# Expert blocks that add into running sums: gather, add on VectorE and scatter in each block of a mixture-of-experts stage

**Profile.** How to read it: one execution, slowest core, us unless ns; L and a number is a source line. 1 busy time by engine, 2 the same in 40 slices (tenths; PEclk the granted TensorE clock), 3 DMA queues, 4 the chain that set the end, 5 groups by cost and what they waited for, 6 DMA issues and landing times. The chain is left out here.

```text
span 1973.9 us, 32692 instructions
## 1 busy us (share of the span) xinstructions
PE 1889.3 (96%) x11545; PEld 1566.6 (79%) x11545; DVE 1412.8 (72%) x1951; ACT 1180.0 (60%) x1900; POOL 324.2 (16%) x388
## 2 busy tenths in 40 slices
PE   8989999998999899999999999989999999999995
PEld 6878888887887667778888888878888888888882
DVE  5347766767999688877311345459999999999975
ACT  6452567427898598654322433336877778777764
POOL 0120012210000121111000000011333332333310
PEclk9999999999999999999999999999999999999997
DMA  6493234677665542243333423347999999999998
GB/s 208 155 323 124 102 123 150 203 256 219 199 201 175 207 142 64 94 143 139 108 127 138 154 86 118 126 163 280 390 388 392 394 385 385 385 391 391 401 372 326
DMA packets 182615, 450.41 MB, mean 228 GB/s; under 512 B 21024, under 2 KB 104352, under 8 KB 156640
## 3 DMA queue, kind: packets, MB, share of 16 engines
q1 hardware_dynamic: 149392, 345.39, 48.4%
q0 software_dynamic: 33104, 103.45, 14.2%
HBM read 363.83 MB, written 98.57 MB: 234 GB/s over the span
## 5 line engine op out<-in xcount | busy, mean ns | idle before, releaser
L115 PE MATMUL cross_ot_ps<-w_w_high,cross_o_high 128*128 128x512 f32 x528 | 211.8, 401 | 0.1
L117 PE MATMUL cross_ot_ps<-w_w_high,cross_o_low 128*128 128x512 f32 x528 | 206.4, 391 | 0.0
L3091 DVE TENSOR_TENSOR cross_low_up<-cross_raw_up,w_w_high 128x2048 fp32r<-128x2048 f32 x66 | 148.2, 2288 | 20.5 <-ACT w_w_high L2844 20.4
L3091 DVE TENSOR_TENSOR w_w_low<-cross_raw_gate,w_w_high 128x2048 fp32r<-128x2048 f32 x68 | 152.8, 2287 | 0.0
L3091 DVE TENSOR_TENSOR cross_low_down<-cross_raw_down,w_w_low 128x2048 fp32r<-128x2048 f32 x64 | 143.4, 2281 | 0.0
L2844 ACT ACTIVATE w_w_high<-cross_raw_gate 128x2048 fp32r<-128x2048 f32 x68 | 126.2, 1907 | 0.0
L2844 ACT ACTIVATE w_w_high<-cross_raw_up 128x2048 fp32r<-128x2048 f32 x66 | 122.5, 1906 | 0.3 <-issue 0.3
L2844 ACT ACTIVATE w_w_low<-cross_raw_down 128x2048 fp32r<-128x2048 f32 x64 | 118.9, 1910 | 0.0
L117 PEld LDWEIGHTS cross_ot_ps<-w_w_high,cross_o_low 128*128 128x128 f32 x528 | 99.1, 188 | 21.5
L115 PEld LDWEIGHTS cross_ot_ps<-w_w_high,cross_o_high 128*128 128x128 f32 x528 | 99.2, 188 | 18.9 <-issue 0.3
L116 PE MATMUL cross_ot_ps<-cross_low_up,cross_o_high 128*128 128x512 f32 x264 | 102.9, 390 | 0.0
(11 more groups left out here) (552 smaller groups left out, 5383.2 us busy)
## 6 DMA issues: line engine op xcount, KB each, us to landing
cross_raw_gate<-in_w_gate_dram SPq DMA_DIRECT2D x66, 1024.0 KB, 8.6
cross_raw_up<-in_w_up_dram SPq DMA_DIRECT2D x66, 1024.0 KB, 9.0
cross_raw_down<-in_w_down_dram SPq DMA_DIRECT2D x64, 1024.0 KB, 9.8
front_pair_raw<-in_w_in_dram SPq DMA_DIRECT2D x9, 1024.0 KB, 7.1
cross_y_kept<-y_rows SPq DMA_DIRECT2D x16, 512.0 KB, 9.7
front_raw<-in_w_in_dram SPq DMA_DIRECT2D x10, 512.0 KB, 5.3
k_t<-front_staged POOLq DMA_DIRECT2D x20, 256.0 KB, 2.6
lf_t<-front_staged_lf POOLq DMA_DIRECT2D x20, 256.0 KB, 3.4
```

The lines of the kernel that those rows point to most:

```text
L115: pe.matmul(out, lhs[0], rhs[0], start=first, stop=False)
L117: return pe.matmul(out, lhs[1], rhs[0], start=False, stop=last)
L3091: dve.tensor_tensor(w_low[s][:, cols], raw[s][:, cols], w_high[s][:, cols].bitcast(F32), ALU.subtract).then_inc(w_low_done[s], 1)
```

**Timings so far.**

| | before |
|---|---|
| median of three runs | 1975.23 us |
| the profiled execution: its time, its span | 1975.6 us, 1973.9 us |
| TensorE busy over the span | 1889.3 us (96%) |
| 1500 to 1600 us: TensorE, VectorE, ScalarE busy | 100.00, 90.81, 76.77 us |
| same stretch: granted clock, DMA share, rate | 1.00, 1.00, 391 GB/s |
| VectorE reading 128x1024 from PSUM (x_low, L3111) | 1.23 us |
| ScalarE copy of y (L2890) | 1.03 us |
| end of the last matmul of the blocks to the end of the span | about 50 us |

**Computes.**

```python
# hier_moe(h): top-1 group of 4, top-2 experts of its 8; weight = group probability * softmax of the two
order = jnp.argsort(expert)                    # 2560 assignments, sorted by expert, padded per expert to 128 rows
xs = x_pad[slot_tok].reshape(nb, 128, D)
def run(inp):
    xb, e = inp
    return (jax.nn.silu(xb @ w_gate[e]) * (xb @ w_up[e])) @ w_down[e]      # 1024 -> 512 -> 1024
ys = lax.map(run, (xs, block_expert))
out = jnp.zeros((T + 1, D)).at[slot_tok].add(ys * slot_w[:, None])
# encoder_layer: x = x + out;   at the end: y = rms_norm(x, g_final)
```

**Change tried.** The rows of x2 in DRAM become running sums. For each block GpSimd waits until the scatter of the block before has landed, gathers the routing weight of each slot (from a small DRAM table `slot_weights` that the kernel now stores once) and the current sum row of each token. VectorE computes weight * result + sum straight from PSUM into y, in place of the copy by ScalarE, and GpSimd scatters y to `x2_rows`. The end loads ten tiles of x2 rows, without the results and without the products by diagonal matrices; squares and scaled outputs go to tiles of their own.

```diff
                 def scatter(n, final):
...
-                    pool.indirect_dma_start(out=y_rows, in_=y, in_offset=None,
+                    pool.indirect_dma_start(out=x2_rows, in_=y, in_offset=None,
                                             out_offset=bass.IndirectOffsetOnAxis(ap=at, axis=0),
...
+                def gather_sum(n, final):
+                    if isinstance(n, int):
...
+                    else:
+                        pool.wait_ge(y_stored, n * 16)
+                        wait_apart(pool)
+                        pool.tensor_copy(sum_token[:], token_i[:, ds(n, 1)]).then_inc(at_done, 1)
+                        pool.tensor_copy(weight_at[:], weight_i[:, ds(n, 1)]).then_inc(at_done, 1)
+                        pool.wait_ge(at_done, n * 2 + 2)
+                        wait_apart(pool)
+                        row_at, one_at = sum_token[:], weight_at[:]
+                    pool.indirect_dma_start(out=slot_weight[:], out_offset=None, in_=slot_weights,
+                                            in_offset=bass.IndirectOffsetOnAxis(ap=one_at, axis=0),
+                                            bounds_check=2 * T - 1, oob_is_err=False).then_inc(weight_in, 16)
+                    pool.indirect_dma_start(out=row_sum, out_offset=None, in_=x2_rows,
+                                            in_offset=bass.IndirectOffsetOnAxis(ap=row_at, axis=0),
+                                            bounds_check=T - 1, oob_is_err=False).then_inc(sum_in, 16)
...
-                last = skewed(pool, (3, gather), (0, scatter), done=(layout_done, over_slot_done))
+                last = skewed(pool, (3, gather), (0, scatter), (1, gather_sum), done=(layout_done, over_slot_done))
...
-                def copy_y(n, final):          # ScalarE
...
-                    act.activation(y, (xt_ps if final else y_ps)[:], ACT.Copy).then_inc(y_done, 1)
...
-                       (2, round_x), (2, round_gate_later), (0, copy_y))
+                       (2, round_x), (2, round_gate_later))
...
+                def add_y(n, final):           # VectorE, last part of its step
+                    if final:
+                        dve.wait_ge(w_used["gate"], ready(2 * n + 3))
+                    else:
+                        dve.wait_ge(w_used["down"], ready(2 * n + 1))
+                    dve.wait_ge(weight_in, n * 16 + 16)
+                    dve.wait_ge(sum_in, n * 16 + 16)
+                    dve.scalar_tensor_tensor(y, (xt_ps if final else y_ps)[:], slot_weight[:, 0:1], row_sum, ALU.mult,
+                                             ALU.add).then_inc(y_done, 1)
...
                 sp.wait_ge(y_stored, last * 16 + 16)
                 for t in range(NT):
-                    for c in range(2):
-                        sp.dma_start(y_of(t, c), y_rows[c * T + t * P:c * T + (t + 1) * P, :]).then_inc(y_in[t], 16)
+                    sp.dma_start(x2_kept[t], x2_rows[t * P:(t + 1) * P, :]).then_inc(y_in[t], 16)
```

More of the change, by code:

```diff
@@ L2444, in cross_and_experts @@
 def cross_and_experts(nc, tag, q_t, q_landed, q, kv_t, keys, prompt_keys_in, early_values, prompt_values_in, x1_rows, co_high, co_low, co_at, ident, eps, x2_rows, g_ffn, w_rg, b_rg, w_re, b_re,
-                      h_rows, w_gate, w_up, w_down, y_rows, g_final, outputs):
+                      h_rows, w_gate, w_up, w_down, slot_weights, g_final, outputs):
     NM = 2 * N_MEM
@@ L2460, in cross_and_experts @@
         v = m.sb("v", [P, NM // P, D])
-        diag_at = m.next_address()
         o_high, o_low = m.sb("o_high", [P, 2, KC, P], F32R), m.sb("o_low", [P, 2, KC, P], F32R)
-        diag = m.over("diag", diag_at, [P, NT // 2, 2, P])
         x2 = m.sb("x2", [P, 2, D])
@@ L2489, in cross_and_experts @@
         row_f, block_f, first_f = (m.sb(s, [P, NA]) for s in ("row_f", "block_f", "first_f"))
-        weight = m.sb("weight", [P, NT, 2])
+        weight, slot_weight = m.sb("weight", [P, 2, NT]), m.sb("slot_weight", [P, 1])
         slot_a, slot_b = m.sb("slot_a", [P, N_EXP]), m.sb("slot_b", [P, N_EXP])
@@ L2493, in cross_and_experts @@
         extra_i = m.sb("extra_i", [P, N_EXP], I32)
-        token_i, result_i = m.sb("token_i", [P, NB], I32), m.sb("result_i", [P, NB], I32)
+        token_i, weight_i = m.sb("token_i", [P, NB], I32), m.sb("weight_i", [P, NB], I32)
         expert_i, last_block = m.sb("expert_i", [P, NB], I32), m.sb("last_block", [P, 3], I32)
@@ L2499, in cross_and_experts @@
         top, total = m.sb("top", [P, 2, HEADS]), m.sb("total", [P, 2, HEADS])
-        token, result = m.sb("token", [P, 1], I32), m.sb("result", [P, 1], I32)
+        token, result, sum_token, weight_at = (m.sb(s, [P, 1], I32) for s in ("token", "result", "sum_token", "weight_at"))
         score_ps, pt_ps, ot_ps, out_ps = (m.ps(s, [P, D]) for s in ("score_ps", "pt_ps", "ot_ps", "out_ps"))
@@ L2517, in cross_and_experts @@
         rows_at, x_high, x_low = (lambda n, t=t: t[:, side(n)] for t in (xn, o_high, o_low))
-        y = x2[:, 0]
+        y, row_sum = x2[:, 0], x2[:, 1]
         flat_xt = xt[:].rearrange("p k t -> p (k t)")
@@ L2547, in cross_and_experts @@
              "count_ready", "slot_done", "layout_done", "over_done", "over_ready", "over_slot_done"))
-        half_nt_ready, half_nt_done, result_laid = m.sem("half_nt_ready"), m.sem("half_nt_done"), m.sem("result_laid")
+        half_nt_ready, half_nt_done, weights_laid = m.sem("half_nt_ready"), m.sem("half_nt_done"), m.sem("weights_laid")
         kinds = ("gate", "up", "down")
@@ L2554, in cross_and_experts @@
         row_in, y_stored = [m.sem(f"row_in{u}") for u in range(2)], m.sem("y_stored")
+        weights_out, sum_in, weight_in, at_done, zeroed = (
+            m.sem(s) for s in ("weights_out", "sum_in", "weight_in", "at_done", "zeroed"))
+        weights_done = m.sem("weights_done")
         (token_done, result_done, xt_ready, x_high_done, x_low_done, silu_done,
@@ L2560, in cross_and_experts @@
         y_in = [m.sem(f"y_in{t}") for t in range(NT)]
-        x2_in, sum_done, end_rstd_done, end_done, end_stored = (m.sem(s) for s in (
-            "x2_in", "sum_done", "end_rstd_done", "end_done", "end_stored"))
+        end_rstd_done, end_done, end_stored = (m.sem(s) for s in (
+            "end_rstd_done", "end_done", "end_stored"))
         x2_kept = [raw[s][:, at * D:(at + 1) * D] for s in ("up", "down", "gate") for at in range(4)]
[L2564 to L2569, removed]
+        out_kept, square_kept = m.over("out_kept", co_at, [P, NT, D]), m.over("square_kept", keys_at, [P, 2, D])
         def group_of(n):
@@ L2675, in first_up, with store_weights @@
                     load_up(n, final)
-                sp.wait_ge(v_ready, NM // P)
[L2678 to L2683, removed]
+                def store_weights():
+                    sp.wait_ge(weights_done, NT)
+                    with nc.allow_non_contiguous_dma(reason="twenty weights of a row"):
+                        sp.dma_start(slot_weights.rearrange("(p a) o -> p (a o)", p=P),
+                                     weight[:].rearrange("p c t -> p (c t)")).then_inc(weights_out, 16)
+                sp.wait_ge(v_ready, NM // P)
+                last = skewed(sp, (1, first_up), (0, load_down), (2, load_gate), after={-1: store_weights})
+                for s, uses in (("up", last + 1), ("down", last), ("gate", last + 2)):
                     sp.wait_ge(w_low_done[s], uses * 2 + PRIME)
[L2685 to L2688, removed]
                 sp.wait_ge(y_stored, last * 16 + 16)
                 for t in range(NT):
-                    for c in range(2):
-                        sp.dma_start(y_of(t, c), y_rows[c * T + t * P:c * T + (t + 1) * P, :]).then_inc(y_in[t], 16)
+                    sp.dma_start(x2_kept[t], x2_rows[t * P:(t + 1) * P, :]).then_inc(y_in[t], 16)
                 for t in range(NT):
                     sp.wait_ge(end_done, t + 1)
-                    sp.dma_start(rows_of(outputs, t // 2, t % 2), y_of(t, 0)).then_inc(end_stored, 16)
+                    sp.dma_start(rows_of(outputs, t // 2, t % 2), out_kept[:, t]).then_inc(end_stored, 16)
                 sp.wait_ge(end_stored, 16 * NT)
@@ L2741, in scatter @@
                     if isinstance(n, int):
-                        if n == 0:
-                            pool.wait_ge(result_laid, 1)
-                        at = result_i[:, n:n + 1]
+                        at = token_i[:, n:n + 1]
                     else:
@@ L2747, in scatter @@
                         wait_apart(pool)
-                        pool.tensor_copy(result[:], result_i[:, ds(n, 1)]).then_inc(result_done, 1)
+                        pool.tensor_copy(result[:], token_i[:, ds(n, 1)]).then_inc(result_done, 1)
                         pool.wait_ge(result_done, n + 1)
@@ L2754, in scatter @@
                         wait_apart(pool)
-                    pool.indirect_dma_start(out=y_rows, in_=y, in_offset=None,
+                    pool.indirect_dma_start(out=x2_rows, in_=y, in_offset=None,
```

(64 more changed lines are left out.)

**After the run.** The edit cost 7.7% of the run time.

The changed kernel took 2126.59 us (median of four runs, 2122.66 to 2129.72) against 1975.36 us for the kernel before on the same chip: a ratio of 1.077, 95% interval 1.0756 to 1.0783. It is 151 us slower.

The account below looks back on a forecast made before the run. The prediction took the block-to-block chain of scatter landing, sum gather and addition as the bound, at 23.2 us a block. Kernel before, longer blocks and shorter end: 1975 + 176 - 13 = 2138 us, range 2065 to 2225 us.

Parts of the forecast that it names:

- The blocks are tied together through the sums, and the chain repeats: Expert loop: each block's scatter must land before the next sum gather; 26.7 us a turn unrelieved, 23.2 us taken, +176 us.
- VectorE, waiting in order for the sums, also holds back the splitting of the next weights: Expert loop: VectorE's in-order wait for the sums delays the next weight splits too; no size of its own.
- The scatter gets the quiet moment, about 6 us, the gather hardly does: Expert loop: longer blocks relieve transfers; scatter lands in about 6 us instead of 8.9, sum gather stays near 10.3 us.
- Two copies 2.5 us, the issue of the gather of the weights up to 2.85 us: GpSimd, between scatter landing and sum gather: index copies with semaphores about 2.5 us, weight gather issue up to 2.85 us.
- The ScalarE copy that leaves and 4.6% more bytes in the loop are small beside it: Expert loop: the dropped ScalarE copy and 4.6% more bytes are small beside the block chain; no time given.
- The end loads 5.2 MB in place of 10.5 MB, 13 us saved: Kernel end: 5.2 MB of x2 sums loaded instead of 10.5 MB of results, saving about 13 us at some 400 GB/s.
- The way to a faster kernel: both transfers come near the 2.6 us of an idle DMA, and the chain hides: Expert loop: gather 5 to 6 us, chain about 16 us, hidden under TensorE; 1962 us; chance of faster 0.07.

**Why the prediction held, and where its terms missed.**

The main cause: adding into DRAM rows makes every expert block wait for the one before through two indirect transfers, a scatter that must have landed and a gather of the sums behind it. One turn of that chain is longer than the 17.7 us that TensorE needs for a block, and it repeats 32 times. From first to last scatter the kernel went from 17.41 to 22.49 us a block, 162.5 us in all. With the scatter sent to another tensor and the wait for it dropped, all transfers and arithmetic kept, the kernel took 2010.0 us instead of 2126.6 us: 117 us of the 151 us hang on the wait for that landing. The same wait also held back the gather of h, the rows that the experts work on. With that gather issued ahead of the wait the kernel still took 2126.5 us, so the chain through the sums is enough for the whole loss. With the gather of the weights moved ahead of the wait, which takes some 2.7 us of steps out from behind the landing, it took 2065.3 us.

- **The blocks are tied together through the sums, and the chain repeats.** Right, and it decided the outcome. The chain of waits in the trace shows it in a row: add 1.3 us, 0.8 us to GpSimd, scatter 10.0 us, 2.7 us of copies and the gather of the weights, sums 10.1 us. That is a slow turn of 25 us. Where the sums came in 5.5 us (issued at 1619.30, there at 1624.83 us) a turn took 19.5 us. The mean of all 32 turns is 22.5 us. The prediction had only this branch. Of the 18 turns longer than 22 us in the loop, eight ran over a second one that it did not foresee: scatter landed, rows of h gathered (8.9 us from 1483.97 us), TensorE's work on them, and only then the add. That branch is about as long, so it left the time where the sums alone would have put it. The Trainium skill, page "DMA: Bandwidth & Descriptors", section "Two DMAs through the same engine are not ordered", says that a transfer that reads what another wrote must wait for that one's completion semaphore; by it the wait can't be dropped while the rows are shared. No run here read shared rows without the wait; the one that dropped it used a tensor of its own.
- **VectorE, waiting in order for the sums, also holds back the splitting of the next weights.** Right. With the gather of h moved out of the way, TensorE waited 80.3 us in 17 blocks for split up-weights, behind 98.1 us of VectorE waiting for sums.
- **The scatter gets the quiet moment, about 6 us, the gather hardly does.** This step was wrong, and in the opposite direction. The scatter landed in 8.7 to 10.9 us, median 10.1 us, 4 us above the estimate, while the sum gather took 5.5 us in the fast turn of the trace's chain. VectorE splits the next weights right behind its add, the buffers so freed are refilled from 1609.44 us on, and the scatter issued at 1607.90 us meets those loads. For the gather it depends on the loads of the gate weights: in the fast turn they were issued at 1623.33 us, 4.0 us after the gather, in the slow one at 1641.77 us, 1.7 us after it. Over the 14 turns in which the add waited for the sums this holds throughout: the add came 5.3 to 5.8 us after the gather where those loads were issued 2.5 us or more behind it, and 7.1 to 10.5 us after it where they were issued earlier. No run moved the loads by themselves.
- **Two copies 2.5 us, the issue of the gather of the weights up to 2.85 us.** Too long by 2.7 us in 21 of 28 turns: both together took 2.7 us from the landing to the issue of the sum gather (1616.6 to 1619.3 us). In the other seven they took 4.4 to 6.5 us. This overestimate, and the fast turns' short sum gathers, stood against the scatter's underestimate. So 5.5 us more per block was forecast and 5.1 us measured: that the sum came out so close with these terms wrong is luck.
- **The ScalarE copy that leaves and 4.6% more bytes in the loop are small beside it.** For the bytes alone this is neither shown nor refuted, but the step left out what the change adds to GpSimd's queue. With the scatter sent elsewhere and all gathers kept, but nobody on TensorE's path waiting for the sums, the kernel took 1995.0 us, 33 us above the 1962 us that the shorter end alone would give by estimate. ScalarE waited 75.6 us (41.1 + 34.5) of 500 us for weight loads, for which it had not waited before. Yet the chain of 1500 to 1900 us in that run holds the gather of h for 28.3% and no weight load, and 21.9 of TensorE's 24.2 us of idle time in 1400 to 1900 us were waits for rows of h, asked for later by a busier GpSimd. No run separated bytes from that. In the changed kernel itself a block lasts 22.5 us, and the DMA share is 0.80 to 0.89 where it was 1.00.
- **The end loads 5.2 MB in place of 10.5 MB, 13 us saved.** Right: last scatter to end of span 34.4 us against 47.6 us, 13.2 us less. The row that the step rests on shows 16 of the twenty loads; the other four write `cross_y_kept_rest`.
- **The way to a faster kernel: both transfers come near the 2.6 us of an idle DMA, and the chain hides.** It didn't happen, since the weight loads keep the DMA engines busy: the last scatter of the kernel before, alone, took 2.6 us, those of the loop 8.9 us. The Trainium skill, page "DMA: Bandwidth & Descriptors", section "Issuing engines are not separate DMA queues", says that transfers from all issuing engines run on the same 16 DMA engines and interleave; the trace agrees, 2.6 us alone against 10.1 us beside loads issued by another engine.

The rival that the trace itself suggests is that the wait, standing ahead of the gather of h in GpSimd's queue, starves TensorE, which waited 94.6 us in 19 blocks for rows of h. That branch is real, 12.1% of the chain of 1400 to 2060 us is the gather of h, but it is not needed for the loss. With that gather issued ahead of the wait the kernel took 2126.5 us, no change: the add then waited for the sums in every turn, at 22.4 us a block. With the wait put alone into the kernel before, where no result is read back, it took 1973.4 us, no change from 1974.9 us. Two branches of about the same length start at the scatter's landing, and freeing one leaves the other. How long a block would be in the changed kernel with only the branch through h left was not measured.

Taken together, from 1975 us: the shorter end gives 13 us; traffic and extra work on GpSimd and VectorE cost 33 us (1995.0 us measured); the chain through the one sum tile 15 us (2010.0 us measured); the wait for the scatter's landing 117 us (2126.6 us measured).

**What to carry to other kernels.**

A running sum in DRAM turns a pipeline of independent blocks into a chain of two transfer latencies per block. Add the landing times as they are under the loop's own load, here about 10 us for the scatter and 5.5 to 10 us for the gather, not the 2.6 us of a lone transfer. Compare the sum with the time of a block, and keep the results in rows of their own if the chain is longer. When an engine is seen waiting for an input after a change, move that input earlier before believing it, and look for a second branch from the same event: here 95 us of such waits were worth nothing, as another branch was as long, while some 2.7 us a block taken out ahead of both branches were worth 61 us.

**What the runs showed of the hardware.**

- GpSimd's small instructions stretch beside a VectorE subtraction that reads two SBUF tiles. In the changed kernel the 128x1 copy took 0.18 us with VectorE idle (1616.84 us), and the same 0.18 us beside a VectorE subtraction with one input in PSUM (1637.58 us). With the scatter sent to another tensor it took 1.34 us at 1620.05 us, ending with VectorE's subtraction of two SBUF tiles. In the changed kernel one copy started at 2068.16 us and ended at 2070.42 us, just after the first of two such subtractions ended at 2070.37 us; GpSimd's rows and VectorE's:

```profile
2068.16 2.26 POOL L2766 COPY cross_weight_at<-cross_weight_i 128x1 int32 x1
2071.23 2.28 POOL L2770 DMA_INDIRECT cross_slot_weight<-slot_weights,cross_weight_at  x1 [0.81 <-POOL cross_weight_at L2766]
```

```profile
2068.08 2.29 DVE L3093 TENSOR_TENSOR cross_low_down<-cross_raw_down,w_w_low 128x2048 fp32r<-128x2048 f32 x1
2070.28 2.29 DVE L3093 TENSOR_TENSOR w_w_low<-cross_raw_gate,w_w_high 128x2048 fp32r<-128x2048 f32 x1
```

  The Trainium skill, page "SBUF — State Buffer", section "Who interferes with whom", says that a VectorE instruction with two SBUF inputs contends with a GpSimd instruction that reads SBUF, and one with at most one SBUF input, outside the 2-port modes, does not; all three sizes of the copy agree. The issue of an indirect gather stretches too: 1.05 us at 1617.94 us with VectorE idle for most of it, 2.28 us at 2071.23 us beside the second subtraction, and 2.72 us at 1621.31 us beside another.

- Idle gaps cost TensorE its clock. After a pause of 5.98 us before the transposes at 1606.80 us the granted clock was 0.50, the level of 1.2 GHz, in 1606 to 1609 us and in 1610 to 1614 us, and 1.00 again in 1615 to 1622 us. At the lower level the matmuls followed one another at 0.43 us instead of 0.23 us. The mean of 1600 to 1700 us was 0.90, against 1.00 in the kernel before. TensorE was not in the chain there, but it was from 1492.94 us on. There, at a granted clock of 0.50 in 1493 to 1498.5 us, the eight transposes took 1.97 us and nine matmuls followed at 0.43 us each, against 0.88 us and 0.23 us in the chain of the kernel before. By estimate from these figures that is some 2.9 us of one turn. What the clock cost over the whole loop was not measured.
